# Stacked sine layers, GpSimd weight parts, and tables loaded ahead of x in a hybrid encoder layer

**Profiler page.** One profiled execution on the slowest core, in us unless ns is written; L12 is line 12 of the kernel. 1 busy time (PEld: TensorE's weight loads), 2 busy tenths in 40 slices (PEclk: granted clock), 3 DMA queues, 4 the chain that ended last, 5 costly groups with the idle time before them and its releaser, 6 DMA issues.

```text
span 1248.4 us, 17036 instructions; the slowest of 8 cores (1234.4 to 1248.4 us)
## 1 busy us (share of the span) xinstructions
PE 1112.3 (89%) x5388; PEld 487.2 (39%) x5388; DVE 503.8 (40%) x674; ACT 597.8 (48%) x873; POOL 141.6 (11%) x136
## 2 busy tenths in 40 slices
PE   4588998788876689879999999999999999999997
PEld 1133444432222233344444444444444444444443
DVE  5888544654534277663333357530100110020011
ACT  6896755555643355442222247783066026305610
POOL 0489710000000000110010100000000000000000
PEclk9899998998888699989999999999999999999999
DMA  8448656654557377559964554672244125224301
GB/s 237 147 110 199 127 171 124 143 127 119 127 133 202 103 186 188 120 125 207 156 82 70 85 218 151 205 252 77 93 152 152 48 87 185 85 84 153 119 17 51
DMA packets 110790, 169.11 MB, mean 135 GB/s; under 512 B 23179, under 2 KB 72685, under 8 KB 109425
## 3 DMA queue, kind: packets, MB, share of 16 engines
q1 hardware_dynamic: 62113, 132.37, 32.2%
q0 software_dynamic: 48592, 35.66, 20.3%
HBM read 159.61 MB, written 54.53 MB: 172 GB/s over the span
## 4 chain that ended last, share of the span: by engine, by line
PE 70%; DVE 8%; issue 7%; ACT 7%; DMA 6%; DVEq 0%; POOL 0%; ACTq 0%; SPq 0%; POOLq 0%
PE ps L903 18%; PE ps L888 17%; PE ps L647 6%; DVE arena L1201 5%; PE ps L851 4%; PE ps L855 4%; PE ps L866 2%; PE ps L841 2%; PE ps L845 2%; PE ps L758 2%; DVE arena L1198 2%; DMA arena<-w_in 2%; PE ps L759 2%; ACT arena L1057 2%; ACT arena L932 2%
## 5 line engine op out<-in xcount | busy, mean ns | idle before, releaser
L888 PE MATMUL ps<-arena 128*128 128x512 bf16 x1024 | 225.4, 379 | 3.4 <-ACT arena L1151 2.0
L903 PE MATMUL ps<-arena 128*128 128x512 bf16 x1024 | 221.7, 379 | 0.0
L1198 DVE TENSOR_TENSOR arena<-ps,arena 128x1024 bf16<-128x1024 f32 (+2 forms) x144 | 132.9, 928 | 190.9 <-ACT arena L932 104.2
L932 ACT ACTIVATE arena<-ps 128x512 bf16<-128x512 f32 (+2 forms) x208 | 131.1, 631 | 142.4 <-PE ps L851 90.8
L1210 DVE RECIPROCAL stats<-stats 128x1 f32<-128x1 f32 (+1 forms) x50 | 8.1, 162 | 390.7 <-ACT stats L932 390.6
L903 PEld LDWEIGHTS ps<-arena 128*128 128x128 bf16 x1024 | 100.2, 98 | 120.8
L888 PEld LDWEIGHTS ps<-arena 128*128 128x128 bf16 x1024 | 99.4, 98 | 122.3 <-issue 5.3
L935 ACT ACTIVATE tabj<-ps 128x1024 bf16<-128x1024 f32 x32 | 32.8, 1025 | 211.1 <-PE ps L903 198.3
L647 PE MATMUL ps<-arena 128*128 128x512 bf16 x384 | 97.8, 403 | 10.5 <-DVE arena L1201 6.5
L932 ACT ACTIVATE ps<-ps 128x512 f32<-128x512 f32 x128 | 74.7, 583 | 47.3 <-PE ps L888 46.9
L489 POOL TENSOR_TENSOR arena<-arena 128x512 f32<-128x512 f32 x64 | 88.4, 1381 | 54.4 <-ACT arena L932 47.9
(11 more groups left out here) (141 smaller groups left out, 1295.4 us busy)
## 6 DMA issues: line engine op xcount, KB each, us to landing
arena<-wff_bf_scratch SPq DMA_DIRECT2D x64, 512.0 KB, 3.5
arena<-x SPq DMA_DIRECT2D x32, 512.0 KB, 15.0
dk<-arena SPq DMA_DIRECT2D x32, 256.0 KB, 2.4
wff_bf_scratch<-w_ff POOLq DMA_DIRECT2D x16, 512.0 KB, 6.9
arena<-dk SPq DMA_DIRECT2D x32, 256.0 KB, 5.2
dz<-arena SPq DMA_DIRECT2D x32, 256.0 KB, 2.7
arena<-dz SPq DMA_DIRECT2D x32, 256.0 KB, 4.2
bd<-arena SPq DMA_DIRECT2D x32, 256.0 KB, 2.7
```

Source lines behind the costliest of these rows:

```text
L888: m = pe.matmul(psb(ff1_bank(tb, f)), w1b[n % 3][:, k, (f % 2) * 128:(f % 2) * 128 + 128], hnT[:, k, tb * 512:(tb + 1) * 512], start=(k == ...
L903: m = pe.matmul(psb(2 * s + half), fT[:, f, q * 128:(q + 1) * 128], wff2[:, f, half * 512:(half + 1) * 512], start=(f == 0), stop=(f == 31))
L932: return ac.activation(out=o, in_=in_, func=func, bias=bias, scale=scale)
L1198: return ve.tensor_tensor(out=o, in0=a, in1=b, op=op)
```

**Old kernel.**

- median of the timed runs: 1249.85 us
- profiled execution, its own time: 1249.97 us
- its span on the slowest core (core 2): 1248.4 us
- spans of the 8 cores: 1234.4 to 1248.4 us
- PE / ACT / DVE / POOL busy: 89% / 48% / 40% / 11%
- chain that ended last: PE 70%, DVE 8%, issue 7%, ACT 7%, DMA 6%
- first 38.4 us: PE / DVE / ACT / POOL busy: 14.55 / 23.58 / 25.09 / 3.01 us

**Reference program.**

```python
feats = jnp.concatenate([t, jnp.cos(fr * w), -jnp.sin(fr * w)], axis=-1)      # 2048 x 33
h = jnp.sin(f1 * (feats @ w1 + b1))                                            # 2048 x 64
h = jnp.sin(f2 * (h @ w2 + b2))                                                # 2048 x 64
h = (h @ w3).reshape(L, 2, 2, 512)
h = h * (jnp.exp(-t[:, :, None, None] * deltas) + 0.05)
h = h * lax.rsqrt(jnp.sum(h * h, axis=(0, 2), keepdims=True) + EPS)
```

**Change tried.** The feature table is stacked: the two token halves of a chunk pair lie on 66 partitions, the weights of both layers become block-diagonal, so each sine layer has two chunks of 128 partitions in place of four of 64 (in layer two, the weights were written twice side by side before, and the result lay doubled on 128 partitions; now the last operation puts each half into its place in h2T, which has 64 partitions). A sine on a scratch column is put ahead of the layers on ScalarE. The two subtractions for the weight parts WM and WL go from VectorE to GpSimd, the cast to bf16 between them from ScalarE to VectorE; w3 moves to another address, which the last two x tiles use, so their loads wait for the second subtraction. The waits of TensorE on WM and WL stand before the second and third product of the loop. The loads of deltaRow and of the transform tables stand ahead of the loads of x. The host code lays out the tables accordingly.

```diff
@@ -72,9 +72,9 @@
...
     rowp_d = dt_in("rowp", [1, NROWP])
-    featsT_d = dt_in("featsT", [33, L])
-    fw1_d = dt_in("fw1", [33, 64])
-    fw2_d = dt_in("fw2", [64, 128])
+    featsT_d = dt_in("featsT", [66, 1024])
+    fw1_d = dt_in("fw1", [66, 128])
+    fw2_d = dt_in("fw2", [128, 128])
     fw3_d = dt_in("fw3", [64, 2048])
...
@@ -150,17 +150,16 @@
...
         WL = view(90 * KB, [128, 2048], BF16)
-        fw1 = view(94 * KB, [33, 64], F32)
-        fw2 = view(94 * KB + 256, [64, 128], F32)
-        featsT = view(96 * KB, [33, L], F32)
-        h2T = view(104 * KB, [128, L], F32)
+        fw1 = view(94 * KB, [66, 128], F32)
+        fw2 = view(94 * KB + 512, [128, 128], F32)
+        featsT = view(96 * KB, [66, 1024], F32)
+        h2T = view(104 * KB, [64, L], F32)
         WH = view(192 * KB, [128, 2048], BF16)
...
-        fa, fs1, fq, fe = [[view((o + 2 * j) * KB, [64 if j == 1 else 128, 512], F32) for o in (128, 136, 48, 56)]
-                           for j in range(4)]
+        fa, fs1, fq, fe = [[view((o + 2 * j) * KB, [128, 512], F32) for o in (128, 136)] for j in range(4)]
         rH = view(144 * KB, [128, 1024], F32)
-        w3 = view(148 * KB, [128, 2048], F32)
+        w3 = view(172 * KB, [128, 2048], F32)
         HM, HL = ring(148, 2, [128, L], BF16)
...
@@ -232,7 +231,7 @@
...
         consts, small_ld, norm_ld, filt_ld = sem("consts"), sem("small_ld"), sem("norm_ld"), sem("filt_ld")
-        skip_ld, tab_ld, w3_ld = map(sem, ("skip_ld", "tab_ld", "w3_ld"))
+        skip_ld, tab_ld, w3_ld, sin_tab = map(sem, ("skip_ld", "tab_ld", "w3_ld", "sin_tab"))
         xt_ld = sems("xt_ld", 8)
...
@@ -313,25 +312,26 @@
...
-            for c in (slice(0, 1024), slice(1024, 2048)):
+            for c in (slice(0, 512), slice(512, 1024)):
                 sp.dma_start(out=featsT[:, c], in_=featsT_d[:, c]).then_inc(small_ld, 16)
...
             sp.dma_start(out=w3[64:128, :], in_=fw3_d).then_inc(w3_ld, 16)
+            sp.dma_start(out=deltaRow, in_=rowp_d[:, R_DELTA:R_DELTA + 512].partition_broadcast(128)
+                         ).then_inc(filt_ld, 16)
+            sp.dma_start(out=tabj[:, 0:896], in_=tabS_d.rearrange("p a b -> p (a b)")).then_inc(filt_ld, 16)
             for i in range(NT):
                 wait_past(sp, xt_ld[i % 8], 16 * (i // 8))
+                if i == 14:
+                    sp.wait_ge(f_wp, 2)
                 sp.dma_start(out=xt[i], in_=x[i * 128:(i + 1) * 128, :]).then_inc(xt_ld[i % 8], 16)
...
                     sp.dma_start(out=sel, in_=sel_d).then_inc(norm_ld, 16)
-                if i == 7:
-                    sp.dma_start(out=deltaRow, in_=rowp_d[:, R_DELTA:R_DELTA + 512].partition_broadcast(128)
-                                 ).then_inc(filt_ld, 16)
-                    sp.dma_start(out=tabj[:, 0:896], in_=tabS_d.rearrange("p a b -> p (a b)")).then_inc(filt_ld, 16)
...
@@ -481,6 +481,11 @@
...
                 pl.memset(fsum[o], 0.0).then_inc(f_ss, 1)
+            pl.wait_ge(w3_ld, 32)
+            pl.wait_ge(f_wa, 48)
+            pl.tensor_tensor(out=w3, in0=w3, in1=WH, op=ALU.subtract).then_inc(f_wp, 1)
+            pl.wait_ge(f_wm, 1)
+            pl.tensor_tensor(out=WL[0:64, :], in0=w3[0:64, :], in1=WM[0:64, :], op=ALU.subtract).then_inc(f_wp, 1)
...
@@ -566,21 +571,15 @@
...
-            def hidden_layer(layer, g):
-                for t in range(2):
-                    ch = 2 * g + t
-                    if layer == 0:
-                        pe.matmul(PS[0:64, 2 * ch, :], fw1, featsT[:, ch * 512:(ch + 1) * 512], start=True, stop=True
-                                  ).then_inc(f_p1, 1)
-                    else:
-                        pe.wait_ge(f_q, ch + 1)
-                        pe.matmul(psb(2 * ch + 1), fw2, fs1[ch], start=True, stop=True).then_inc(f_p2, 1)
-
             def hidden_layers():
...
                 pe.wait_ge(consts, 6)
-                for k in range(4):
-                    hidden_layer(k // 2, k % 2)
+                for ch in range(2):
+                    pe.matmul(psb(2 * ch), fw1, featsT[:, ch * 512:(ch + 1) * 512], start=True, stop=True
+                              ).then_inc(f_p1, 1)
+                for ch in range(2):
+                    pe.wait_ge(f_q, ch + 1)
+                    pe.matmul(psb(2 * ch + 1), fw2, fs1[ch], start=True, stop=True).then_inc(f_p2, 1)
...
@@ -591,7 +590,11 @@
...
                     pe.matmul(psb(d), HM[:, cols], WH[:, wc], start=True, stop=False)
+                    if w == 0 and d == 0:
+                        pe.wait_ge(f_wm, 1)
                     pe.matmul(psb(d), HM[:, cols], WM[:, wc], start=False, stop=False)
+                    if w == 0 and d == 0:
+                        pe.wait_ge(f_wp, 2)
                     pe.matmul(psb(d), HL[:, cols], WL[:, wc], start=False, stop=True).then_inc(f_hp, 1)
...
@@ -660,11 +663,9 @@
...
                 pe.wait_ge(f_wa, 48)
-                pe.wait_ge(f_wm, 1)
-                pe.wait_ge(f_wp, 2)
                 pe.wait_ge(filt_ld, 32)
                 pe.wait_ge(norm_ld, 48)
-                pe.wait_ge(f_a, 8)
+                pe.wait_ge(f_a, 4)
                 for w in range(STEPS):
...
@@ -934,22 +935,15 @@
...
-            def hidden_layer(layer, g):
-                rows = slice(0, 64 if layer == 0 else 128)
-                for t in range(2):
-                    ch = 2 * g + t
-                    n = 4 * layer + ch
-                    a, e, q = fa[ch][rows, :], fe[ch][rows, :], fq[ch][rows, :]
-                    ac.wait_ge(f_a, n + 1)
-                    act(e, a, AF.Sin, 0.125).then_inc(f_sin, 1)
-                    act(q, a, AF.Sin, 0.25).then_inc(f_sin, 1)
-                    ac.wait_ge(f_sin, 4 * n + 2)
-                    act(e, e, AF.Square).then_inc(f_sin, 1)
-                    act(a, q, AF.Square).then_inc(f_sin, 1)
-
-            def filter_weights():
-                ac.wait_ge(f_wp, 1)
-                ac.copy(out=WM, in_=w3).then_inc(f_wm, 1)
+            def hidden_layer(layer, ch):
+                n = 2 * layer + ch
+                a, e, q = fa[ch], fe[ch], fq[ch]
+                ac.wait_ge(f_a, n + 1)
+                act(e, a, AF.Sin, 0.125).then_inc(f_sin, 1)
+                act(q, a, AF.Sin, 0.25).then_inc(f_sin, 1)
+                ac.wait_ge(f_sin, 4 * n + 2)
+                act(e, e, AF.Square).then_inc(f_sin, 1)
+                act(a, q, AF.Square).then_inc(f_sin, 1)
...
@@ -963,11 +957,10 @@
...
             def hidden_layers():
-                hidden_layer(0, 0)
-                hidden_layer(0, 1)
-                filter_weights()
-                hidden_layer(1, 0)
-                hidden_layer(1, 1)
+                act(nrc[:, 0:1], epsT[:, 0:1], AF.Sin).then_inc(sin_tab, 1)
+                for layer in range(2):
+                    for ch in range(2):
+                        hidden_layer(layer, ch)
...
@@ -1215,52 +1208,43 @@
...
-            def hidden_in(layer, g):
-                rows = slice(0, 64 if layer == 0 else 128)
-                for t in range(2):
-                    ch = 2 * g + t
-                    n = 4 * layer + ch
-                    ve.wait_ge((f_p1, f_p2)[layer], ch + 1)
-                    ve.wait_ge(consts, 9)
-                    wait_past(ve, f_q, n - 3)
-                    ts(fa[ch][rows, :], PS[rows, 2 * ch + layer, :], fc[layer][rows, :], fb[layer][rows, :],
-                       ALU.mult, ALU.add).then_inc(f_a, 1)
-
-            def hidden_out(layer, g):
-
-                rows = slice(0, 64 if layer == 0 else 128)
-                for t in range(2):
-                    ch = 2 * g + t
-                    n = 4 * layer + ch
-                    a, e, q = fa[ch][rows, :], fe[ch][rows, :], fq[ch][rows, :]
-                    ve.wait_ge(f_sin, 4 * n + 4)
-                    stt(e, e, 0.5, q, ALU.subtract, ALU.mult).then_inc(f_e, 1)
-                    ve.wait_ge(f_e, n + 1)
-                    dst = fs1[ch] if layer == 0 else h2T[:, ch * 512:(ch + 1) * 512]
-                    stt(dst, a, 0.5, e, ALU.subtract, ALU.mult).then_inc(f_q, 1)
-
-            def filter_weights(part):
-
-                if part == 0:
-                    ve.wait_ge(w3_ld, 32)
-                    ve.wait_ge(f_wa, 48)
-                    tt(w3, w3, WH, ALU.subtract).then_inc(f_wp, 1)
+            def hidden_in(layer, ch):
+                n = 2 * layer + ch
+                ve.wait_ge((f_p1, f_p2)[layer], ch + 1)
+                ve.wait_ge(consts, 9)
+                wait_past(ve, f_q, n - 1)
+                ts(fa[ch], psb(2 * ch + layer), fc[layer], fb[layer], ALU.mult, ALU.add).then_inc(f_a, 1)
+
+            def hidden_out(layer, ch):
+
+                n = 2 * layer + ch
+                a, e, q = fa[ch], fe[ch], fq[ch]
+                ve.wait_ge(f_sin, 4 * n + 4)
+                stt(e, e, 0.5, q, ALU.subtract, ALU.mult).then_inc(f_e, 1)
+                ve.wait_ge(f_e, n + 1)
+                if layer == 0:
```

(38 more changed lines are left out.)

**Estimate beforehand.** It took the filter loop's start, first VectorE scaling at 41.18 us, as the bound. Weight loads 19.6, subtraction to 25.1, cast to 26.5, split to 31.5-33.5, scaling at 34-35.5; 6 us saved: 1249.85 - 6 = 1244 us, range 1240.5 to 1248.

**Effect.** The kernel now needs 0.51% less time.

The changed kernel takes 1241.25 us (median of 11 runs, 1238.5 to 1244.72) against 1247.96 us for the kernel before (10 runs). The ratio is 0.9949, 95% interval 0.9934 to 0.9964: by it 6.4 us less, with 4.5 to 8.2 us inside the interval (the plain medians are 6.7 us apart). The change is clear of the noise, and well inside 2%.

A forecast was written before the change was run, and what follows sets the result against it.

The forecast's parts named there:

- the first scaling, at 41.18 us on the slowest core, gates the rest: Start of the filter loop: VectorE's first scaling bounds the kernel, behind the last sine tiles (2.89 us) and splitting (4.7 us).
- 5.7 to 7.2 us are saved there: Start of the filter loop: first scaling at 34 to 35.5 us instead of 41.18.
- the shift passes nearly whole to the end: After the loop's start: later steps are paced against one another, so 6 us of the saving reach the end.
- the forecast 1244: Whole kernel: 1249.85 - 6 = 1244 us, range 1240.5 to 1248.
- The weights as the new chain: Before the filter loop: weight parts set the start; loads land at 19.6 us, early tables moving that 1 us either way.
- GpSimd's subtractions: Weight parts before the loop: about 5.5 us for 128x2048, from 1.38 us per 128x512; the first ends at 25.1.
- The split beside GpSimd: Before the loop: VectorE's split (4.7 us alone) runs beside GpSimd's second subtraction, costs 5 to 7 us, ends 31.5 to 33.5.
- the forecast 26.5: Before the loop: end of VectorE's cast of the weights to bf16, two 0.69 us pieces after 25.1; the split follows.
- its 34 to 35.5 us: Start of the filter loop: time of the first scaling, after the split and last sine tiles costing 2.1 us, not 2.9.
- The prediction took the sine layers off the path: Sine layers on ScalarE: the work halves, layer two finishes near 20 us and no longer sets the start.

**Why the prediction was right, and where a step of it was off.**

**The main cause.** Stacking the sine layers, two chunks of 128 partitions in place of four, brought the start of the filter loop forward: its first scaling on VectorE came 5.3 us earlier, at 36.70 us instead of 41.97 (medians of the cores), and the kernel took 6.4 us less. With the four chunks put back alone, the first scaling came at 45.62 us, and the kernel was 0.25% slower than before (ratio 1.0025, 1.0002 to 1.0048) instead of 0.51% faster. The other parts are smaller and one has the other sign: with both weight subtractions put back from GpSimd to VectorE the first scaling came 2.45 us earlier still, and with the table loads behind x and without the early sine, both together, 1.35 us later.

**What bounds the kernel there, and that an earlier start passes through.** The prediction said that the first scaling, at 41.18 us on the slowest core, gates the rest, that 5.7 to 7.2 us are saved there, and that the shift passes nearly whole to the end. The direction held: 5.3 us saved at the first scaling, 6.4 (4.5 to 8.2) in the timed runs, against 6 forecast. That the two numbers came so close is in part luck. The saving at the start lay below its range, and the loop added what was missing: from its first to its last filter scaling it took 111.1 us in the changed kernel and 112.9 in the kernel before, which the prediction did not foresee and whose reason is open. With both subtractions on VectorE the start was 2.45 us earlier, the loop took its 112.9 us, and the time was the same, 1241.7 us. About 2 us of the distance from the forecast 1244 to the measured 1241.25 belong to the kernel before, which took 1247.96 us in ten runs, not 1249.85 as in the first two.

**The weights as the new chain.** Right: their loads released GpSimd's subtraction at 20.07 us on the slowest core (19.6 forecast), and everything up to the first product hangs on them.

**GpSimd's subtractions.** The prediction scaled 1.38 us per 128x512 to 5.5 us for 128x2048. They took 4.06 and 4.36 us, and 0.45 us of the second was a wait for a cast of VectorE. The 1.38 us was an average over free additions of 1.16 us and held ones of up to 1.98; but even four free ones would make 4.6 us, so the time also grows more slowly than the size.

**The split beside GpSimd: the step that failed.** The prediction said that VectorE's splitting of h2T into bf16 parts and GpSimd's second subtraction run side by side, and that the split costs 5 to 7 us for it. It took 8.5 us, from 25.84 to 34.35. They do not run side by side: the split's second cast stood until GpSimd was done, 4.54 us in place of 0.69, and with that subtraction alone put back on VectorE it took 0.68. The split began 0.7 us before the forecast 26.5, behind a shorter first subtraction, and so the first scaling missed its 34 to 35.5 us by a little over 1 us. The prediction had a row that shows the wait, a cast of 1.35 in place of 0.69 us in the kernel before, and read it as a slowdown. The row of GpSimd beside it:

```profile
43.82 2.72 POOL L489 TENSOR_TENSOR arena<-arena 128x512 f32<-128x512 f32 x2 [35.06 <-ACT arena L932]
```

The first of these two additions ends at 44.98 us. The cast started at 44.17 and ended at 45.53, 0.55 us behind it, as the long cast of the changed kernel ended 0.55 us behind the subtraction. It waited for what was left of a short GpSimd operation. The Trainium skill, SBUF — State Buffer, section "SBUF: two separate sides", says that the port pair which VectorE and GpSimd share is an exclusive lock: a VectorE operation in a two-port mode or with two SBUF inputs and a GpSimd operation exclude one another, and whichever starts first has the pair for its whole instruction. The traces agree: casts and two-input sine operations were held (4.54 and 4.52 us), a GpSimd subtraction waited in its turn for the rest of the VectorE operation that ran when it began, and scalings with one input in PSUM kept their 0.67 to 0.69 us beside GpSimd's additions.

**The function table.** The prediction took the sine layers off the path, done near 20 us. They were done at 20.8 on ScalarE, and yet they were not off it. With the table loads behind x and without the early sine, ScalarE's function-table load of 1.28 us moved VectorE's last sine operations by about 1.5 us. GpSimd's first subtraction then held more of them, and the cast of the weights began 1.29 us after GpSimd's end instead of 0.58 (medians of the cores). That is half of the 1.35 us by which the first scaling came later; the other half came from a later release of GpSimd, at 20.6 us instead of 19.9, whose cause is open.

**What to carry to other kernels.**

Before moving work from VectorE to GpSimd so that both run at once, look which VectorE operations will fall into GpSimd's long ones: a cast or a two-input operation there waits for the whole of it (0.69 us became 4.54 here), so a slack of several us on VectorE can be no slack. Work that fills half the partitions is worth stacking when it stands in a serial start; ScalarE's instruction took as long for 64 partitions as for 128 (618 and 619 ns for 512 elements). When the start of a long woven loop moves, check the shift at the loop's end too, since the loop can add or eat a third of it (1.8 of 5.3 us here).

**What the runs showed of the hardware.**

A VectorE cast or sine operation caught by a weight subtraction on GpSimd ended 0.54 or 0.55 us after GpSimd's end, on every core of every kernel that has one (24.12 to 24.67 and 30.43 to 30.98 on the slowest core of the changed kernel).

The wait goes both ways. GpSimd's subtraction of 128x2048 took 4.05 or 4.06 us where no VectorE operation was running when it began. Where a two-input operation was with more than a tenth of a us to go, it took 3.92 us and what was left of that operation, up to 4.59 us. The one of 64x2048 with a bf16 result took 4.36 us with 0.45 us of a cast left, which is the same 3.9: half the partitions take as long. GpSimd's time is not proportional to the row length either, 1.16 us for 128x512 when free.

In the loop, additions of 1.16 us took 1.95 us and more behind VectorE's two-input operations, 16 of 64 in the kernel before and 13 in the changed kernel, the same ones on all eight cores.
